# Prompt attention of a hybrid decoder: two heads at a time on halves of the TensorE array, and the rotations moved ahead of the step-size series

## The edit

In attention, one step i is now a class and two heads (e = 0, 1), eight steps instead of sixteen heads. The two heads of a pair lie on partitions 0 to 63 and 64 to 127 of the same q and k tiles, so each head's scores are a product over 64 rows of the array, each into its own accumulator. TensorE adds the mask first, as an identity in bf16 times the mask. DVE takes the maximum from PSUM, ACT the exponential from PSUM to SBUF. `values` takes v as the stationary operand: head e fills output partitions 64e to 64e + 63, 64 columns of the array, and the output comes out transposed, as it is needed; the inverse denominators are spread over the partitions by two small products. DVE copies the transposed probabilities of e = 0, ACT those of e = 1. The factor 1/8 moves into ACT's copy of the q tiles. `qr` and `kr` have two buffers; `sc_s` and `ptn` of the sampled tokens share room with `sc`. At a layer's head, DVE's series is cut into four pieces behind the rotations of rounds 0 to 3. At the start x comes in eight DMAs, the first weight unit's high part is taken before x, and the five tables are loaded by POOL.

```diff
-        kr = reg.take(4, P)
+        qr = reg.take(2, 6, P)
+        kr = reg.take(2, 4, P)
         vr = reg.take(4, P)
         v_res = reg.take(4, P)
+        sc_at = reg.at
         sc = reg.take(2, KEYS)
-        pt = reg.take(KEYS)
+        pt = reg.take(2, KEYS)
...
         def _(sp):
-            sp.dma_start(part, A["x0"]).then_inc(x_ld, 16)
-            for name, t in (("ident", ident), ("swap", swap), ("tri", tri), ("tri_s", tri_s), ("bmask", bmask)):
-                sp.dma_start(t[:, :], A[name]).then_inc(const_ld, 16)
+            for k in range(KT):
+                sp.dma_start(part[:, k, :], A["x0"][:, k, :]).then_inc(x_ld[k], 16)
...
+                def scores(i):
+                    r, p = i // 2, i % 2
+                    bufs = [claim(L, T_ATT, 0, 2 * i + e) for e in range(2)]
                     pe.wait_ge(staged, 4 * L + r + 1)
...
+                    for buf in bufs:
+                        for lo, n in ((0, SEQ), (SEQ, 2 * P)):
+                            nc.tensor.matmul(acc[buf][:, lo:lo + n], ident_b[:, :], mask[:, r, lo:lo + n],
+                                             start=True, stop=False)
+                    for g, lo, n in ((0, 0, SEQ), (1, SEQ, P), (2, SEQ + P, P)):
+                        for e, buf in enumerate(bufs):
+                            rows = slice(HD * e, HD * e + HD)
+                            keys = qkvT[rows, 6 + p, 0:SEQ] if g == 0 else kr[rows, r % 2, 2 * (g - 1) + p, :]
+                            mm = nc.tensor.matmul(acc[buf][:, lo:lo + n], qr[rows, r % 2, 2 * g + p, :], keys,
+                                                  start=False, stop=g != 1)
+                            if g == 2:
+                                mm.then_inc(acc_done, 1)
...
+                def values(i):
+                    r, p = i // 2, i % 2
+                    pe.wait_ge(pt_done, 16 * L + 2 * i + 3)
+                    pe.wait_ge(ot_done, 8 * L + i + 1)
+                    pe.wait_ge(vr_done, 4 * L + r + 1)
                     for j in range(6):
...
+                        for e in range(2):
+                            cols = slice((2 * p + e) * HD, (2 * p + e + 1) * HD)
+                            v = vtok[:, j, cols] if j < 4 else v_res[:, 2 * (j - 4) + p, HD * e:HD * e + HD]
+                            mm = nc.tensor.matmul(X[3][HD * e:HD * e + HD, 0:P], v, pt[:, e, j * P:(j + 1) * P],
+                                                  start=j == 0, stop=j == 5)
...
+                    pe.wait_ge(o_norm, 8 * L + i + 1)
+                    for e in range(2):
+                        mm = nc.tensor.matmul(X[3][HD * e:HD * e + HD, P:2 * P],
+                                              rowinv[:, e:e + 1].to_broadcast([P, HD]), ident[:, :],
+                                              start=True, stop=True)
                     mm.then_inc(ot_t, 1)
...
+                pe.wait_ge(mask_ld, 32 * L + 32)
+                pe.wait_ge(ident_set, L + 1)
                 turn_v(0)
...
+                scores(0)
+                for i in range(2 * RES):
+                    if i > 0:
+                        turn_probs(i - 1, 1)
+                        values(i - 1)
+                        if i % 2 == 0:
+                            turn_v(i // 2)
+                    turn_probs(i, 0)
+                    if i + 1 < 2 * RES:
+                        scores(i + 1)
+                turn_probs(2 * RES - 1, 1)
+                values(2 * RES - 1)
...
+            high(0, 0)
             dt_high(0)
-            act.wait_ge(x_ld, 16)
             for k in range(KT):
+                act.wait_ge(x_ld[k], 16)
                 nc.scalar.activation(xhi[:, k, :], part[:, k, :], ACT.Copy).then_inc(xh_ready, 1)
-            for u in range(AHEAD):
+            for u in range(1, AHEAD):
                 high(0, u)
...
                             evac(L, T_QKV, 0, 3 * j + c, u, 0, qkvT[:, 12 + j, :], ACT.Copy)
-                    if j == 1:
+                    if j == 4:
                         act.wait_ge(dt_scan, L + 1)
                         nc.scalar.activation(de_t, de_t, ACT.Exp).then_inc(de_ready, 1)
...
-                    for e in range(2):
...
+                    nc.scalar.activation(qr[:, r % 2], by_class[:, 0:6, :, r:r + 1].squeeze(), ACT.Copy)
+                    nc.scalar.activation(kr[:, r % 2], by_class[:, 8:12, :, r:r + 1].squeeze(), ACT.Copy)
                     nc.scalar.activation(vr, by_class[:, 14:18, :, r:r + 1].squeeze(), ACT.Copy)
                     act.drain().then_inc(staged, 1)
+                def turned_probs(i):
...
+                    act.wait_ge(pt_t, 16 * L + 2 * i + 4)
+                    nc.scalar.activation(pt[:, 1, :], px01[:, 0:KEYS], ACT.Copy).then_inc(pt_done, 1)
                 stage(0)
-                for r in range(RES):
...
+                for i in range(2 * RES):
+                    if i > 0:
+                        turned_probs(i - 1)
+                    for e in range(2):
+                        b = (T_ATT + e) % 2
+                        act.wait_ge(s_max, 16 * L + 2 * i + e + 1)
+                        act.wait_ge(pt_t, 16 * L + 2 * i + e + 1)
+                        nc.scalar.activation(sc[:, e, :], acc[b][:, 0:KEYS], ACT.Exp, bias=rowmax[:, e:e + 1],
+                                             accum_out=rowsum[:, i % 2, e:e + 1])
                         act.drain().then_inc(s_exp, 1)
-                    if r + 1 < RES:
...
+                        act.sem_inc(acc_free[b], 1)
+                    if i % 2 == 0 and i // 2 + 1 < RES:
+                        stage(i // 2 + 1)
+                turned_probs(2 * RES - 1)
                 def gate(m, k):
...
+                def dt_ratio():
+                    dve.wait_ge(dt_exp, L + 1)
+                    nc.vector.tensor_scalar(d_z, d_e, 2.0, None, ALU.add)
...
+                def dt_terms(js):
+                    for j in js:
+                        nc.vector.scalar_tensor_tensor(d_e, d_e, 2.0 / (2 * j + 1), d_z2, ALU.add, ALU.mult)
+                        dve.drain()
...
+                def dt_sums():
+                    nc.vector.scalar_tensor_tensor(d_e, d_e, 2.0, d_z, ALU.add, ALU.mult)
+                    dve.drain()
...
+                dve.wait_ge(rope_ld, 32 * L + 32)
                 for j in range(6):
                     for c in range(2):
...
+                    if j == 0:
+                        dt_ratio()
+                    elif j == 1:
+                        dt_terms(range(7, 3, -1))
+                    elif j == 2:
+                        dt_terms(range(3, 0, -1))
+                    elif j == 3:
+                        dt_sums()
...
+                nc.vector.tensor_copy(ident_b[:, :], ident[:, :]).then_inc(ident_set, 1)
...
+                def row_max(i, e):
+                    b = (T_ATT + e) % 2
+                    dve.wait_ge(acc_done, COUNTED * L + N_ATT + 2 * i + e + 1)
+                    if i > 0:
+                        dve.wait_ge(s_exp, 16 * L + 2 * i + e - 1)
+                    nc.vector.tensor_reduce(rowmax[:, e:e + 1], acc[b][:, 0:KEYS], AX_X, ALU.max, negate=True)\
+                      .then_inc(s_max, 1)
...
+                def probs(i):
+                    dve.wait_ge(pt_t, 16 * L + 2 * i + 3)
+                    dve.wait_ge(pv_done, 8 * L + i + 1)
+                    nc.vector.tensor_copy(pt[:, 0, :], px01[:, 0:KEYS]).then_inc(pt_done, 1)
+                def inverse(i):
+                    dve.wait_ge(s_exp, 16 * L + 2 * i + 2)
+                    nc.vector.reciprocal(rowinv, rowsum[:, i % 2, 0:2]).then_inc(o_norm, 1)
+                def output(i):
+                    r, p = i // 2, i % 2
+                    dve.wait_ge(ot_t, 8 * L + i + 1)
+                    nc.vector.tensor_copy(ob[:, 0:P], X[3][:, P:2 * P])
...
+                    nc.vector.tensor_tensor(oT[:, p, 0:SEQ].rearrange("p (n r) -> p n r", r=RES)[:, :, r:r + 1].squeeze(),
+                                            X[3][:, 0:P], ob[:, 0:P], ALU.mult).then_inc(ot_done, 1)
...
+                for i in range(2 * RES):
+                    row_max(i, 0)
+                    row_max(i, 1)
+                    if i > 0:
+                        output(i - 1)
+                        if i % 2 == 0:
+                            v_class(i // 2)
+                    probs(i)
+                    inverse(i)
+                output(2 * RES - 1)
...
+            low(0, 0)
+            for name, t in (("swap", swap), ("ident", ident), ("tri", tri), ("tri_s", tri_s), ("bmask", bmask)):
+                pool.dma_start(t[:, :], A[name]).then_inc(const_ld, 16)
+            for u in range(1, AHEAD):
                 low(0, u)
             with pool.Fori(0, DEPTH) as L:
                 hold(pool, x_ready, 16 * L + 8)
-                for t, name in ((restarts, "restart"), (cosT, "cos"), (sinT, "sin")):
...
+                for t, name in ((cosT, "cos"), (sinT, "sin")):
```

(2 more changed lines are left out.)

189 lines of the change are left out of this document (43 added, 146 removed).

## What the kernel has to compute

```
proj = x @ w_in                               # z, xBC, dt, q, k, v, gates
dt = softplus(dt_raw + dt_bias)               # step sizes of the scan, 32 heads
q, k = rotate(q), rotate(k)                   # first 16 of 64 dims
for (window, dilation) in ((128,1),(512,4),(2048,16)):     # 4 heads each
    s = q @ k(at distances 0, d, .., window) / 8, invalid ones -inf
    o, lse = softmax(s) @ v, logsumexp(s)
o = sum over the three groups of softmax(lse) * o          # per head slot
```

## Where the time went without the edit

| | us |
|---|---|
| median of 3 runs | 2938.66 (2935.78 to 2939.66) |
| profiled execution | 2938.64 |
| its span, first to last instruction | 2937.1 |
| prompt attention, each of two layers | 92.6 |

### Its profile

One profiled execution on the slowest core, in us unless ns is written; L12 is line 12 of the kernel. 1 busy time (PEld: TensorE's weight loads), 2 busy tenths in 40 slices (PEclk: granted clock), 3 DMA queues, 4 the chain that ended last, 5 costly groups with the idle time before them and its releaser, 6 DMA issues.

```text
span 2937.1 us, 53722 instructions
## 1 busy us (share of the span) xinstructions
PE 2681.7 (91%) x21264; PEld 2521.7 (86%) x21264; DVE 1275.6 (43%) x1938; ACT 1070.1 (36%) x1545; POOL 1080.1 (37%) x835
## 2 busy tenths in 40 slices
PE   5978899999799989999879788999997999899996
PEld 5966688888699989999879666888887999899996
DVE  4243277777721352021351523777776114410213
ACT  2231265565522243132232413456554222431323
POOL 3310244444343343334343012444443333434433
PEclk9989999999899999999989899999998999999998
DMA  3221323333222222222222223233332222222222
GB/s 122 80 111 67 137 98 122 106 134 122 91 77 88 86 66 89 89 86 86 73 74 79 97 101 110 101 124 134 108 122 85 91 84 81 72 86 86 86 90 77
DMA packets 66780, 280.50 MB, mean 96 GB/s; under 512 B 8384, under 2 KB 8832, under 8 KB 60064
## 3 DMA queue, kind: packets, MB, share of 16 engines
q1 hardware_dynamic: 51312, 184.51, 18.8%
q0 software_dynamic: 15280, 93.40, 8.8%
HBM read 248.81 MB, written 29.07 MB: 95 GB/s over the span
## 4 chain that ended last, share of the span: by engine, by line
PE 77%; DVE 11%; ACT 3%; issue 2%; POOLq 2%; POOL 1%; ACTq 1%; DMA 1%; DVEq 1%; SPq 0%
PE acc L413 20%; PE acc L414 20%; PE acc L416 19%; DVE region L1426 2%; POOLq L1773 2%; PE px L677 1%; PE acc L642 1%; PE px L735 1%; PE px L747 1%; DVE region L1544 1%; PE px L597 1%; PE acc L573 1%; DVE region L1538 1%; PE acc L458 1%; PE acc L835 1%
## 5 line engine op out<-in xcount | busy, mean ns | idle before, releaser
L413 PE MATMUL acc<-xhi,whi 128*128 128x272 f32 x3552 | 999.6, 299 | 6.9 <-ACT region L892 3.6
L1678 POOL TENSOR_TENSOR wring_parts<-wring,whi 128x1024 fp32r<-128x1024 f32 x257 | 625.2, 2435 | 978.2 <-ACT whi L885 973.3
L414 PE MATMUL acc<-xlo,whi 128*128 128x272 f32 x3552 | 967.0, 290 | 0.0
L416 PE MATMUL acc<-xhi,wring_parts 128*128 128x272 f32 x3552 | 742.5, 290 | 0.0
L413 PEld LDWEIGHTS acc<-xhi,whi 128*128 128x128 f32 x3552 | 677.6, 191 | 29.7 <-issue 22.5
L414 PEld LDWEIGHTS acc<-xlo,whi 128*128 128x128 f32 x3552 | 677.3, 191 | 3.1
L885 ACT ACTIVATE whi<-wring 128x1024 fp32r<-128x1024 f32 x343 | 362.0, 1056 | 863.7 <-DMA wring<-in_wst 757.0
L416 PEld LDWEIGHTS acc<-xhi,wring_parts 128*128 128x128 f32 x3552 | 561.4, 190 | 0.0
L413 PE MATMUL acc<-region_parts,whi 128*128 128x272 f32 x1792 | 488.7, 291 | 14.8 <-DVE big_parts L1602 8.0
L414 PE MATMUL acc<-big_parts,whi 128*128 128x272 f32 x1536 | 418.9, 291 | 0.0
L416 PE MATMUL acc<-region_parts,wring_parts 128*128 128x272 f32 x1792 | 370.5, 288 | 0.0
(11 more groups left out here) (233 smaller groups left out, 3054.3 us busy)
## 6 DMA issues: line engine op xcount, KB each, us to landing
wring<-in_wst SPq DMA_DIRECT2D x343, 512.0 KB, 3.4
region<-scratch_ac POOLq DMA_DIRECT2D x16, 1088.0 KB, 6.5
region<-in_st POOLq DMA_DIRECT2D x16, 1024.0 KB, 5.2
out_stout<-region POOLq DMA_DIRECT2D x16, 1024.0 KB, 5.2
big<-in_kc POOLq DMA_DIRECT2D x16, 768.0 KB, 5.9
big<-in_vc POOLq DMA_DIRECT2D x16, 768.0 KB, 5.9
out_kv<-region POOLq DMA_DIRECT2D x2, 3264.0 KB, 9.4
region<-in_x SPq DMA_DIRECT2D x1, 2176.0 KB, 9.3
```

The lines of the kernel that those rows point to most:

```text
L413: nc.tensor.matmul(o, w_hi_, hi, start=first, stop=False)
L414: nc.tensor.matmul(o, w_hi_, lo, start=False, stop=False)
L416: mm = nc.tensor.matmul(out[:, 512 * h:512 * h + HT], w_lo_, parts(h)[0], start=False, stop=last)
L1678: pool.tensor_tensor(wlo[:, slot, :], whole[:, slot, :], whi[:, slot, :].bitcast(F32), ALU.subtract)\
```

## Timing with the edit

The kernel now needs 3.0% less time.

The kernel after takes 2849.47 us (median; 2845.52 to 2852.87), the kernel before in the same comparison 2937.22: a ratio of 0.9703, 95% interval 0.9685 to 0.9721. The forecast was 2851, its range 2834 to 2878. The profiled execution took 2851.52 us, 87.1 less than the one of before.

The account below looks back on a forecast made before the run. TensorE was taken as the bound, 77% of the chain that ended last. Head 25.1, start 2.4 and attention 59.8 less 0.4 for a cast give 86.9 us: 2938.6 to 2851.7, say 2851, range 2834 to 2878.

Parts of the forecast that it names:

- What bounds: Whole kernel: TensorE is 77% of the chain that ended last, so only removing its waits or its work pays.
- The head: Start of each layer: with rotations first, both TensorE waits and the slow swap product behind each go, 25.1 us.
- The series: Layer's head: VectorE's series, in four pieces, fits its idle time behind rounds with 3 us to spare each; cost zero.
- Halves run at once: Attention: half-array products of different halves overlap, so pairs take half price; scores 1.31 us instead of 2.61 a step.
- A change of shape: Attention: each change of tile shape on TensorE costs 0.14 us, four of them 0.56 us a step.
- The step: Attention, from the end of one step's scores (two heads) to the next's: the chain sums to 6.8 us.
- A layer's attention: Prompt attention: 5.3, 5.4, 43.0 and 9.0 us in parts, 62.7 against 92.6; 29.9 us less a layer.
- The start: Launch: the first weight unit's high part ahead of the x copies gains 2.4 us, between zero and 4.7.
- Row and column halves that don't overlap: Rival in attention: row halves don't overlap, 2875 us; column halves neither, 2896; chance 0.05 for one half, 0.04 for both.
- Low clock through attention: Rival: the clock stays low through attention, some 38 us more a layer, 2928 us; chance 0.08.
- A dear change of shape: Rival in attention: emptying the array at each shape change costs far more; at 2 us each 2970 us; chance 0.04.
- Head gain not obtained: Rival at the layer's head: cos and sin or a weight's low part come late, the 25.1 us stay, 2876; chance 0.05.

Follow-up runs that it names:

- head_alone: The kernel before with only the layer's head changed: rotations ahead of the series, series in four pieces, cos and sin loaded first; 2909.8 us, ratio 0.9909.
- scores_apart: The kernel after with the same score products reordered: all three of the first head, then all three of the second; 2866.0 us, ratio 0.9764 to before.
- values_apart: The kernel after with the same value products reordered: six of the first head, then six of the second; 2861.4 us, ratio 0.9743 to before.

## Review

### Why the prediction was right, step by step

- **What bounds.** Right: of the 87.1 us TensorE is busy 45.9 us less and idle 41.2 less, and the clock came back as the waits went (0.84 to 0.95 over attention).
- **The head**, 25.1 us: 26.6 in the two stretches, and head_alone obtains the same heads without the rest. The series cost nothing, as predicted.
- **Halves run at once.** The step on which most hung, and no row showed 64 rows. The reordered kernels settle it: 0.96 us of a step's scores and 0.89 of its values and inverses are the pairing, 15.4 and 14.2 us in sixteen steps. With the 19.0 us of the second buffer that is most of attention's 61.7, as far as they add; what the rest of the edit gives (no division, no transposing back of the output, ACT's share of the copies) was not undone alone.
- **A change of shape** at 0.14: 0.16.
- **The step**, 6.8 us: 6.80 in the rows. Inside it ACT's copy was taken at 0.95 and lasts 0.81, with the hand-overs 1.08; scores came to 1.50 with the change of shape included.
- **A layer's attention**, 62.7 us: 61.8. By parts, step 0 to the end of its scores 4.35 against 5.3; on to the end of the scores of step 1, 6.8 against 5.4; six steps 41.3 against 43.0; the last 9.35 against 9.0. The third was too long because gathering costs 0.2 us in a step and not 0.3 (my 3.4 us of idle ACT should have read 3.6, 6.8 less 3.2), and a step without it takes 6.6. The second was too short because I charged the lower clock to the first step alone:

```profile
162.85 1.34 PE L597 MATMUL px<-ident,region 128*128 128x128 f32 x6 [2.09 <-ACTq L1000]
164.22 1.46 PE L582 MATMUL acc<-region,ident_b 128*128 128x512 bf16 x4
165.62 2.01 PE L588 MATMUL acc<-region 64*128 64x512 f32 x12
```

  From the end of the first scores at 160.77, maximum, one exponential and the turn took 3.45 us, where I had a maximum and two exponentials at 3.15. Mask and scores took 3.34 us to 167.56, where I had 2.2.
- **The start**, 2.4 us: 2.5 in this trace, and that they agree is partly luck. The high part begins 3.3 us earlier, at 13.30, and the first product 2.9 us earlier, and by the estimate above the move alone would do as much, though no run shows it; the first swap product then lies where the slow phase leaves it, 2.5 to 4.1 us earlier in the nine traces. What I had wrong is the x pieces, which I took as a matter of issue time alone: without the move they bring TensorE 1.9 us forward, and the move then adds 0.6 to 1.6 us, not 2.4.
- **Not foreseen:** the first pair of layer 1 takes 1.7 us more. TensorE waits 2.73 us for ACT there, before 2.21, and the products behind it run at the lower clock. The windows over that place, first in after, then in before:

```profile
1440.00:1447.00 7.00, 4.27 (x22) 4.17 (x22) 0.00 (x0) 5.84 (x8) 5.45 (x9) 0.76 0.77 243
...
1483.00:1490.00 7.00, 4.79 (x38) 4.45 (x37) 1.80 (x2) 4.98 (x8) 4.72 (x9) 1.00 0.48 151
```

  Nothing ties this to the edit, for kernels with one code at this place come out both ways. In five of the thirteen traces, those with waits of 2.27 to 2.73 us there (head_alone among them, with before's attention), the lower level follows and the pair takes 23.6 to 24.0 us. In the other eight, with waits of 1.26 to 2.21 us, the clock stays at 1.00 and the pair takes 22.1 to 22.5.

- **Rivals.** Row and column halves that don't overlap: refuted by scores_apart and values_apart. Low clock through attention: refuted by the 1.00 of the later steps. A dear change of shape: refuted at 0.16 us. Head gain not obtained: refuted by head_alone.

### What to carry to other kernels

Products that fill half of the rows or columns should be issued in alternation between the halves: the order alone was worth 17 us here for the scores and 12 for the values, with the same products. Once the heavy work is paired, look for the engine that copies between two stages with nothing beside it: cutting ACT's copy in two and spreading its gathering over two steps gave another 13 us of attention. And an edit that is right in its sum can be right for a wrong reason: undo each part alone, from the finished kernel, because two edits to the same chain can cover for each other, and ask of a difference of 1 or 2 us in one trace how far traces of the same code differ there.

### What the runs showed of the hardware that I had not expected

- Products on different halves overlapped wherever they were neighbours here, also values of one head with the inverses of the other: 28 records took 2.57 us in values_apart, where one after the other is 3.06.
- A 2.2 MB load in one DMA held up a load of 0.2 KB from another queue: issued at about 3.5 us, it landed at 10.5 to 10.7 us in three traces, and at 8.5 to 9.1 in ten with the same 2.2 MB in eight pieces.
- The lower clock can last for different times under the same instructions: in scores_apart it was granted from 1573 us past 1590 in layer 1, in layer 0 for the 12.3 us from 161.0 to 173.3. And under the same instructions it can come or stay away: behind the wait in layer 1's first pair it came in five traces of thirteen.
